# Norms with compact roots and a per-tile modulation, and the first two weight slabs of a stage interleaved, in a hybrid S5 and differential-attention decoder step

### What is the reference?

```python
def rms_norm(x, g):
    y = x * lax.rsqrt(jnp.mean(x * x, axis=-1, keepdims=True) + EPS)
    return y * g

def modulate(x, g, shift, scale):
    return rms_norm(x, g) * (1.0 + scale) + shift

def swiglu_ffn(h, w13, w2):
    a, b = jnp.split(h @ w13, 2, axis=-1)
    return (jax.nn.silu(a) * b) @ w2

# layer 0: x += gate * s5_mixer(...)            (stage "glu" ends it)
#          x += gate * swiglu_ffn(modulate(x))  (norm 1, stages "up0", "down0")
#          k, v = split(modulate(x) @ w_kv)     (norm 2, stage "kv")
# layer 1: q = modulate(x) @ w_q                (the root of norm 2 again, stage "q")
#          x += gate * (attention(q, k, v) @ w_o)        (stage "wo")
#          x += gate * swiglu_ffn(modulate(x))  (norm 3, stages "up1", "down1")
```

### What was edited?

The squares of the last tile are no longer added by POOL: ACT squares it into `sql`. The sum over the width now has the tokens on the partitions (five blocks of 128 tokens, 4 equal columns each), so that ACT takes the root and DVE the reciprocal of a 128x5 tile. DVE builds five diagonal matrices from it, and TensorE spreads them by a product with ones into PSUM banks 6 and 7, from where the scaling reads. This is a second use of a PSUM set in each norm; ACT gives it back after the modulation (`norm_read`), and in norm 2 copies it to `rstd` for q as it does so. In the modulation DVE now scales tile k+2 right after the low part of tile k, in place of turns of two. TensorE takes the first two slabs together: for each tile k, the products of both. The `down` stages keep their order. (Left out of the diff: the names of two semaphores, and the call of `norm_read(3)` behind `apply("up1")`.)

```diff
@@ -93,9 +93,9 @@
 
 
     PLAN = [("front", 2, 0),
-            ("glu", 8, 0), ("norm1", 1, 0), ("up0", 22, 0), ("down0", 8, 0), ("norm2", 1, 0), ("kv", 16, 0), ("q", 8, 0),
+            ("glu", 8, 0), ("norm1", 2, 0), ("up0", 22, 0), ("down0", 8, 0), ("norm2", 2, 0), ("kv", 16, 0), ("q", 8, 0),
             ("qtok", 10, 0), ("attn", 0, 0),
-            ("ohead", 8, 0), ("wo", 8, 0), ("norm3", 1, 0), ("up1", 22, 0), ("down1", 8, 0), ("y", 5, 0)]
+            ("ohead", 8, 0), ("wo", 8, 0), ("norm3", 2, 0), ("up1", 22, 0), ("down1", 8, 0), ("y", 5, 0)]
     USES, seen = {}, [0, 0]
     for name, n, s0 in PLAN:
         USES[name] = tuple(seen)
@@ -161,6 +161,8 @@
     t2 = keep("t2", [P, 2, T])
     rstd = keep("rstd", [P, T])
     sqs = rstd
+    sql = t1[:, 0, :]
+    diag = t2[:, :, :].rearrange("p a t -> p (a t)")[:, 0:5 * P].rearrange("p (i c) -> p i c", i=5)
     sqt = keep("sqt", [P, HALF])
     ident = keep("ident", [P, P])
     ones = keep("ones", [P, P])
@@ -170,7 +172,8 @@
     lsum = keep("lsum", [P, 4])
     pages = keep("pages", [1, DB * PAGES], I32)
     mark = keep("mark", [P, 96])
-    spots = iter(range(17, 96))
+    spots = iter(range(17, 88))
+    root5 = mark[:, 88:93]
 
     def spare():
 
@@ -356,6 +359,7 @@
             return t.rearrange("p (a b) -> p a b", a=2)
 
         NTOK = [P] * QB + [DB * DS]
+        FIVE = [i * P for i in range(QB)] + [T - P]
 
 
         def slab_source_rows(n):
@@ -537,9 +541,17 @@
                 name = f"norm{n}"
                 wait_set(name, 0)
                 pe.wait_ge(sq_ready, n)
-                for h in range(2):
-                    last = mm(ps[:, h, 0:HALF], ones[:, :], halves(sqs[:, :])[:, h, :], start=True, stop=True)
+                pe.wait_ge(sql_ready, n)
+                for i, at in enumerate(FIVE):
+                    mm(ps[:, 0, 4 * i:4 * i + 4], sqs[:, at:at + P], ones[:, 0:4], start=True, stop=False)
+                    last = mm(ps[:, 0, 4 * i:4 * i + 4], sql[:, at:at + P], ones[:, 0:4], start=False, stop=True)
                 last.then_inc(full[0], 1)
+                wait_set(name, 1)
+                for i, c, w, h, at in ((0, 0, P, 0, 0), (1, 0, P, 0, P), (2, 0, 32, 0, 2 * P), (2, 32, P - 32, 1, 0),
+                                       (3, 0, P, 1, P - 32), (4, P // 2, P // 2, 1, 2 * P - 32)):
+                    pe.wait_ge(diag_ready, 5 * (n - 1) + i + 1)
+                    last = mm(ps[:, 6 + h, at:at + w], ones[:, :], diag[:, i, c:c + w], start=True, stop=True)
+                last.then_inc(full[1], 1)
 
             def head_sum(m, bank, s, n):
 
@@ -554,40 +566,67 @@
                 g0 = n0 - SLABS["glu"]
                 src = gr if name.startswith("down") else hg if name == "glu" else hr
                 kfirst = {"glu": 0, "up0": 8, "kv": 16, "q": 24, "wo": 32, "up1": 40}.get(name)
-                with pe.Fori(0, units // per) as i:
+
+                def slab(i, u, j):
+
+                    n = u * S + j
+                    pe.wait_ge(raw_done[n % 4], (n0 + n) // 4 + 1 + i * (per * S // 4))
+                    return j == S - 1 or slabs[j + 1][0] != slabs[j][0]
+
+                def product(u, j, k, w, v, h, end):
+                    s, (tile, k0, nk) = u % 2, slabs[j]
+                    return mm(ps[:, 4 * s + 2 * tile + h, 0:HALF], ws[:, (u * S + j) % 2, w, k, :],
+                              src[:, k0 + k, v, h * HALF:(h + 1) * HALF], start=(k0 + k == 0 and (w, v) == (0, 0)),
+                              stop=(end and k == nk - 1 and (w, v) == (1, 0)))
+
+                def ends(u, j):
+                    return (full[u % 2] if j == S - 1 else slab_read)
+
+                def first_two():
+
+                    two = [(0, 0), (0, 1)] if S == 2 else [(0, 0), (1, 0)]
+                    for u in range(2 // S):
+                        wait_set(name, u, 0)
+                    end = [slab(0, u, j) for u, j in two]
+                    for k in range(KD):
+                        pe.wait_ge(h_ready, kfirst + k + 1)
+                        for t, (u, j) in enumerate(two):
+                            if name == "q" and k == KD - 1:
+                                head_sum(blockd, 4 * u + 2, u, u + 1)
+                            for w, v in ((0, 0), (0, 1), (1, 0)):
+                                for h in range(2):
+                                    last = product(u, j, k, w, v, h, end[t])
+                            if k == KD - 1:
+                                last.then_inc(ends(u, j), 1)
+
+                def unit(i, u):
+                    s = u % 2
+                    wait_set(name, s, i * (per // 2) + u // 2)
+                    for j, (tile, k0, nk) in enumerate(slabs):
+                        end = slab(i, u, j)
+                        if u == 0 and name.startswith("down"):
+                            for k in range(nk):
+                                pe.wait_ge(g_ready, FT * int(name[-1]) + k0 + k + 1)
+                                for w, v in ((0, 0), (0, 1), (1, 0)):
+                                    for h in range(2):
+                                        last = product(u, j, k, w, v, h, end)
+                        else:
+                            for h in range(2):
+                                for k in range(nk):
+                                    if h and name == "q" and k == nk - 1:
+                                        head_sum(blockd, 4 * s + 2, s, i * per + u + 1)
+                                    for w, v in ((0, 0), (0, 1), (1, 0)):
+                                        last = product(u, j, k, w, v, h, end)
+                        last.then_inc(ends(u, j), 1)
+
+                peeled = not name.startswith("down")
+                if peeled:
+                    first_two()
+                    for u in range(2 // S, per):
+                        unit(0, u)
+                with pe.Fori(1 if peeled else 0, units // per) as i:
                     for u in range(per):
-                        s = u % 2
-                        wait_set(name, s, i * (per // 2) + u // 2)
-                        for j, (tile, k0, nk) in enumerate(slabs):
-                            n = u * S + j
-                            slot, wslot = n % 4, n % 2
-                            pe.wait_ge(raw_done[slot], (n0 + n) // 4 + 1 + i * (per * S // 4))
-                            end = j == S - 1 or slabs[j + 1][0] != tile
-
-                            def product(k, w, v, h):
-                                return mm(ps[:, 4 * s + 2 * tile + h, 0:HALF], ws[:, wslot, w, k, :],
-                                          src[:, k0 + k, v, h * HALF:(h + 1) * HALF], start=(k0 + k == 0 and (w, v) == (0, 0)),
-                                          stop=(end and k == nk - 1 and (w, v) == (1, 0)))
-
-                            if u == 0 and (j == 0 or name.startswith("down")):
-                                for k in range(nk):
-                                    if name == "q" and k == nk - 1:
-                                        head_sum(blockd, 4 * s + 2, s, i * per + u + 1)
-                                    if name.startswith("down"):
-                                        pe.wait_ge(g_ready, FT * int(name[-1]) + k0 + k + 1)
-                                    else:
-                                        pe.wait_ge(h_ready, kfirst + k + 1)
-                                    for w, v in ((0, 0), (0, 1), (1, 0)):
-                                        for h in range(2):
-                                            last = product(k, w, v, h)
-                            else:
-                                for h in range(2):
-                                    for k in range(nk):
-                                        if h and name == "q" and k == nk - 1:
-                                            head_sum(blockd, 4 * s + 2, s, i * per + u + 1)
-                                        for w, v in ((0, 0), (0, 1), (1, 0)):
-                                            last = product(k, w, v, h)
-                            last.then_inc(full[s] if j == S - 1 else slab_read, 1)
+                        unit(i, u)
 
 
             b = claim("cs")
@@ -1034,8 +1073,17 @@
 
             def root(n):
 
+                act.wait_ge(x_ready, KD * n)
+                A(sql, x[:, KD - 1, :], ACT.Square).then_inc(sql_ready, 1)
                 wait_unit(act, f"norm{n}", 0)
-                A(halves(rstd[:, :]), ps[:, 0:2, 0:HALF], ACT.Sqrt, bias=eps[:, 0:1], scale=1.0 / D).then_inc(free[0], 1)
+                A(root5, ps[:, 0, 0:20:4], ACT.Sqrt, bias=eps[:, 0:1], scale=1.0 / D).then_inc(free[0], 1)
+
+            def norm_read(n):
+
+                if n == 2:
+                    A(halves(rstd[:, :]), ps[:, 6:8, 0:HALF], ACT.Copy).then_inc(free[1], 1)
+                else:
+                    nc.scalar.copy(spare(), eps[:, 0:1]).then_inc(free[1], 1)
 
             b = front(act, "cs")
             act.wait_ge(cond_zero, 1)
@@ -1246,10 +1294,12 @@
```

(35 more changed lines are left out.)

### What does the profiler show before the change?

One profiled execution on the slowest core, in us unless ns is written; L12 is line 12 of the kernel. 1 busy time (PEld: TensorE's weight loads), 2 busy tenths in 40 slices (PEclk: granted clock), 3 DMA queues, 4 the chain that ended last, 5 costly groups with the idle time before them and its releaser, 6 DMA issues.

```text
span 2174.7 us, 43736 instructions
## 1 busy us (share of the span) xinstructions
PE 1876.8 (86%) x17139; PEld 1657.2 (76%) x17139; DVE 846.1 (39%) x1408; ACT 735.1 (34%) x1105; POOL 161.4 (7%) x317
## 2 busy tenths in 40 slices
PE   4997999599999995988666888888766699999998
PEld 2573789599999995988523567667536599999998
DVE  6558133432333334126788322222226433233322
ACT  2432333333333123234433554344212233333212
POOL 2010013100000112000011000000003300000000
PEclk9677899799999997998867899989867799999999
DMA  8757642122222222220200599989870122222222
GB/s 249 263 176 246 241 114 77 39 77 87 77 86 68 83 81 58 78 77 20 102 25 0 174 361 364 383 323 341 318 245 30 48 68 87 77 85 72 80 82 72
DMA packets 244997, 300.91 MB, mean 138 GB/s; under 512 B 10188, under 2 KB 195472, under 8 KB 244816
## 3 DMA queue, kind: packets, MB, share of 16 engines
q1 hardware_dynamic: 241752, 290.22, 39.9%
q10 hardware_dynamic: 2432, 8.16, 1.1%
q0 software_dynamic: 704, 0.95, 0.2%
HBM read 291.92 MB, written 7.37 MB: 138 GB/s over the span
## 4 chain that ended last, share of the span: by engine, by line
PE 67%; DVE 10%; DMA 9%; issue 5%; SPq 4%; ACT 3%; POOL 2%; DVEq 0%; POOLq 0%; ACTq 0%
PE ps L568 52%; DMA kpg<-in_cache_k 5%; PE ps L497 4%; DVE t L1748 3%; PE ps L524 2%; SPq L448 2%; SPq L455 2%; DMA vpg<-in_cache_v 2%; DMA raw<-in_w_ada_mix 1%; PE ps L913 1%; PE ps L678 1%; PE ps L817 1%; PE ps L869 1%; DMA raw<-in_w_ada_ffn 1%; DVE l L1828 1%
## 5 line engine op out<-in xcount | busy, mean ns | idle before, releaser
L568 PE MATMUL ps<-hr,ws 128*128 128x288 f32 x5760 | 796.9, 301 | 67.1 <-DVE hr L1718 58.5
L568 PEld LDWEIGHTS ps<-hr,ws 128*128 128x128 f32 x5760 | 787.6, 193 | 77.5 <-issue 38.1
L1712 DVE TENSOR_TENSOR ws<-raw,ws 128x1024 fp32r<-128x1024 f32 x200 | 235.1, 1176 | 702.8 <-ACT ws L1162 702.8
L1162 ACT ACTIVATE ws<-raw 128x1024 fp32r<-128x1024 f32 x200 | 201.7, 1009 | 703.5 <-PE ps L568 644.2
L568 PE MATMUL ps<-gr,ws 128*128 128x288 f32 x2112 | 279.3, 294 | 0.0
L568 PEld LDWEIGHTS ps<-gr,ws 128*128 128x128 f32 x2112 | 279.2, 188 | 0.0
L1328 ACT ACTIVATE kTs<-ps 128x512 f32<-128x512 f32 x256 | 140.1, 597 | 182.9 <-PE ps L497 182.7
L497 PE MATMUL ps<-ident,kpg 128*128 128x128 f32 x1024 | 148.1, 292 | 32.6 <-DMA kpg<-in_cache_k 30.2
L497 PEld LDWEIGHTS ps<-ident,kpg 128*128 128x128 f32 x1024 | 119.8, 149 | 57.4 <-issue 27.5
L524 PE MATMUL ps<-raw,cond 128*32 128x256 f32 x896 | 86.1, 496 | 40.5 <-DMA raw<-in_w_ada_mix 28.6
L568 PE MATMUL ps<-hg,ws 128*128 128x288 f32 x768 | 103.2, 297 | 5.1 <-DVE hg L1732 5.1
(11 more groups left out here) (306 smaller groups left out, 1612.4 us busy)
## 6 DMA issues: line engine op xcount, KB each, us to landing
kpg<-in_cache_k SPq DMA_DIRECT2D x128, 512.0 KB, 5.8
vpg<-in_cache_v SPq DMA_DIRECT2D x128, 512.0 KB, 5.9
raw<-in_ffn_w SPq DMA_DIRECT2D x88, 512.0 KB, 3.7
raw<-in_w_ada_mix SPq DMA_DIRECT2D x48, 512.0 KB, 4.9
raw<-in_w_ada_ffn SPq DMA_DIRECT2D x48, 512.0 KB, 4.6
raw<-in_ffn_w SPq DMA_DIRECT2D x48, 384.0 KB, 3.3
raw<-in_w_ada_kv SPq DMA_DIRECT2D x16, 512.0 KB, 5.3
raw<-in_ssm_w_glu SPq DMA_DIRECT2D x16, 512.0 KB, 4.1
```

What stands on the lines that cost most here:

```text
L568: return mm(ps[:, 4 * s + 2 * tile + h, 0:HALF], ws[:, wslot, w, k, :], src[:, k0 + k, v, h * HALF:(h + 1) * HALF], start=(k0 + k == 0 and ...
L1162: A(ws[:, w, 0, 0:nk, :].rearrange("p k n -> p (k n)"), raw[:, slot, 0:nk, :].rearrange("p k n -> p (k n)"), ACT.Copy).then_inc(slab_high, 1)
L1712: TT(f(ws[:, w, 1, 0:nk, :]), f(raw[:, slot, 0:nk, :]), f(ws[:, w, 0, 0:nk, :]).bitcast(F32), ALU.subtract).then_inc(raw_done[slot], 1)
```

### What were the times without the change?

| what | value |
|---|---|
| time, median of 3 runs | 2162.23 us (2161.13 to 2165.41) |
| the profiled execution: its time, its span | 2176.57 us, 2174.7 us |
| mean granted clock, share of full | 0.899 |
| PE busy, share of the span | 1876.8 us, 86% |
| DVE, ACT, POOL busy | 846.1, 735.1, 161.4 us |
| chain that ended last, by engine | PE 67%, DVE 10%, DMA 9%, issue 5%, SPq 4%, ACT 3%, POOL 2% |
| one tile of a modulation: scale, sample part (two steps), prompt part, high copy, low part | 0.75 DVE, 0.61 and 0.29 POOL, 0.81 ACT, 0.69 ACT, 0.76 DVE us |
| first split after the opening of up0: table load, ACT copy, DVE subtract | 1.28, 1.06, 1.23 us |

### What happened to the run time?

Run time stayed within half a per cent, down by 0.43%.

The changed kernel took 2154.39 us (median of 8 runs, 2146.38 to 2162.96) beside 2164.87 us of the kernel before (8 runs, 2159.96 to 2169.26). The ratio is 0.9957 with a 95% interval of 0.9943 to 0.9972: faster by 9.3 us, 6 to 12 by the interval (the two medians differ by 10.5). The forecast was 2136 us, within 2124 to 2149, a gain of 27 us; the measured gain is about a third of that in the first timing and three fifths in the second.

What follows compares the result with a forecast made beforehand. TensorE was taken to wait in the openings and be the limit elsewhere in the dense stages, so an opening's gain reaches the end. Savings of 11 + 11 + 7 - 2 = 27 us gave 2136 us, range 2124 to 2149.

Steps and rivals of the forecast that it cites:

- 11 each in up0 and up1: Openings of up0 and up1: about 11 us saved each, from a shorter norm, faster tiles and nearly hidden slabs.
- 7 in q: Opening of q, which has no norm: 7 us saved.
- a loss of 2 in kv: Opening of kv: TensorE waits for PSUM set 1 through the whole modulation; no gain, perhaps 2 us lost.
- 11 + 11 + 7 - 2: Whole kernel: savings in up0, up1 and q less the loss in kv, 27 us in all.
- both slabs are nearly hidden: Openings: two slabs need 12 matmuls a tile, 1.6 us at full clock, against 1.85 us a tile.
- exposed split: Third slab, after both slabs end together: table load, copy and subtract are exposed, 3.6 us.
- A tile every 1.85 us: Modulation in the new order: about 3.7 us for two tiles, where a pair took 5.28 us before.
- its 3.7 us: Modulation: low part, scaling, sample part and high copy take about 3.7 us for two tiles.
- The norm was forecast to save 3.3 us: Each norm, up to the first scaling: 3.3 us saved of 10.8 us before.
- 1 to 2 us more had been allowed: Norm's sums: twenty small float32 instructions on TensorE may cost 1 to 2 us over the 2.26 there.
- 2.7 us was forecast for all four: Norm: root and 3.75 us reciprocal shrink to about 2.7 us, with the diagonals and their spreading.
- The other side: Openings: TensorE stays at half clock, also after new pauses; 96 matmuls last 25 us; about 2167 us; slower: 0.03.

Runs made afterwards that it cites:

- second timing: The unmodified change timed again on another chip, beside the kernel before (2168.38 us): 2150.07 us (4 runs), ratio 0.9926 (0.9903 to 0.9949).

### Why was the forecast wrong, point by point?

The forecast was a saving of 27 us (11 each in up0 and up1, 7 in q, a loss of 2 in kv). The main cause of the measured 9 to 16 us is that the norms and the tile pipeline bring the gain, and the interleaving of the first two slabs takes part of it away. The norms with compact roots and the tile pipeline, alone, saved 26 us (ratio 0.9884). The first two slabs together, alone, saved nothing (0.9998): they lost 6.0 us in glu and won 4.9 in q. Put together the two lose 13.1 us in kv, where TensorE waits 16.20 us for a PSUM set that the norm holds to the end of the modulation. Neither part alone has this wait: kv took 125.6 and 132.2 us with each alone, and 136.1 with both. With the old order put back in glu and this wait relaxed the kernel took 2129.5 us, 20.5 us less than the change.

- **The step that failed: only the four modulated stages were counted.** The forecast's sum was "11 + 11 + 7 - 2". But the new order acts in every dense stage except the two `down` stages, so in glu and wo as well. In glu the tiles are there before the weights: TensorE now starts after the split of both slabs, 1.45 us after the last tile's marker in place of 0.70. It makes 96 products in 15.12 us at a granted clock of 0.84 (98 in 14.44 us at 0.89 before), then pauses 3.1 us for the third slab, and runs at 0.83 behind the pause. That costs 5.8 us in the stage and 0.75 us at its start. With glu alone in the old order the kernel took 2146.0 us. wo came out even (+0.6 us, and -0.4 in the second trace).
- **The second step that failed: up0 and up1 were put at 11 us each.** Measured were 8.2 us for up0 with down0, and 7.5 for up1 with all behind it (5.3 in a second trace of the change). The opening of up0 did shrink from 41.1 to 30.7 us, but the forecast took no loss of clock behind the pause: it was 0.84 over 10.7 us, 1.7 us of work. In up1 the clock stayed at 1.00 in the first trace, and 9.6 us were saved up to the last product of down1; 2.1 us of that went again in a longer wait for an output transfer behind it. In the second trace the clock fell to 0.83 and 7.5 us were saved up to that product. Within the opening, both slabs are nearly hidden, as forecast, and the exposed split is 3.09 us where 3.6 was forecast. A tile every 1.85 us was forecast and 1.9 us measured. That this came so near is in part luck, as the durations that the forecast names for two tiles add up to 3.1 us, and its 3.7 us had 0.6 more of which it names no part.
- **The norm was forecast to save 3.3 us and saved 1.9** (from the last x tile to the first scaling 9.1 us, 11.0 before). The ten sums over 128x4 took 4.4 us, where the two of 128x288 had taken 2.26; 1 to 2 us more had been allowed. The larger miss is behind them: root, reciprocal, the diagonals and their spreading took 3.8 us (401.22 to 405.04), 2.8 of it the spreading, where 2.7 us was forecast for all four. The granted clock was 0.52 over these 9 us.
- **q was forecast at 7 us and gave 10.1.** An exposed split of 3.6 us was forecast there too, but TensorE waits only 0.74 us: ACT needs no table load, and a sum over a head stands between the two slabs' ends.
- **kv was forecast to gain nothing and perhaps lose 2 us; it lost 2.6**, by the cause named, the set that ACT gives back after all eight tiles. The mechanism was right. What the forecast left out is its weight: without the wait kv would have saved 10.5 us.
- **The other side** was put as a half clock through whole openings (2167 us). It did not come: the 96 products of up0's opening took 14.9 us, where 12.6 is full clock and 25 had been feared.

With the measured sizes the sum is 8.2 + 7.5 + 10.1 - 2.6 - 5.8 - 0.75 - 0.6 = 16 us. Of the 11 us that are missing to 27, the stages left out make 7.2 and up0 with up1 6.3; kv adds 0.6, and the 3.1 us that q gave beyond its forecast hide a part, which was luck. The second timing of the change has these 16 us (0.9926, 11 to 21 us). The first timing has 9.3 us (6 to 12). How much of that gap is chip, front or chance stays open: the same kernel reached glu at 270.6 us in one trace and at 282.4 us in another.

### What carries over to other kernels?

Interleaving two weight slabs lets both buffers come free at once, so the split of the third stands bare behind them. It pays only where the wait that it fills is longer than this pause plus the clock that the pause may cost (here 3.1 and 2 us): not in glu, where no tile was awaited, and hardly in up0 once the tiles came every 1.9 us (443.6 us in place of 444.1), but in q, where the pause was 0.74 us (68.7 in place of 72.9). Time each part of a change alone before adding them. And where a stage takes a resource earlier than before, look at every other holder in the count that guards it: here a copy placed after the modulation, for which TensorE never waited in the old order, cost 13 us in the new one.

### What did the runs show of the hardware?

- A product of 128x4 in float32 takes two instructions and 0.43 us (ten from 396.82 to 401.22, granted clock 0.50); one of 128x288 took 1.13 us in the kernel before, at 0.50 too. For a width 72 times smaller the time fell only to a bit more than a third. Each narrow product has two loads of 128x128 weights in the trace, 0.55 us together, which suggests that they and not the width set its pace; no run varied it.
- After a pause of 3.0 to 3.1 us the clock went either way. There are 16 such pauses in the six traces with interleaved slabs in glu, up0 or up1; over the 10 us behind it was 0.70 to 0.85 in 13 of them and 1.00 in three, all in up1. After one of 2.1 us in kv it was 0.83 in four traces and 1.00 in one, that with the wait relaxed alone.
- What such a fall costs can be read from wo's end to the last product of down1, where five traces differ in little else: 441.0 us in the two where the clock stayed at 1.00, and 443.1 us in the three where it was 0.83.
- ACT's table load is 1.28 us here, and the copy starts 0.02 us after its end (422.89 and 424.19). From the load's start to the first product of the third slab it is 3.76 us, with copy (1.06) and subtract (1.23) in it. The Trainium skill ("ScalarE: Activation LUTs", What ACT_TABLE_LOAD costs) has the same 1283 ns and about 1380 ns more for draining, 2.66 us in all for a switch. In this place the trace shows no such second part behind the load: with it, load, copy and subtract would make an estimated 4.95 us.
